# First layer of a two-branch attention encoder: the products of the third and fourth head pair spread over the steps in another way, and rotated blocks transposed at the end of a step

### What does this kernel compute?

```python
for l in range(DEPTH):
    h = rmsnorm(x, norm_g[l])
    proj = jnp.einsum('bsd,de->bse', h, w_in[l])
    qa, ka, va, za, qb, kb, vb, zb, ga, gb = jnp.split(proj, split_idx, axis=-1)
    ya = chunked_relbias_attention(heads(qa), heads(ka), heads(va), rel_bias[l])
    ya = jnp.einsum('bse,ed->bsd', ya * jax.nn.silu(za), w_a_out[l])
    qbr, kbr = rope(heads(qb), positions), rope(heads(kb), positions)
    yb = sliding_window_sink_gqa(qbr, kbr, heads(vb), sinks[l])
    yb = jnp.einsum('bse,ed->bsd', yb * jax.nn.silu(zb), w_b_out[l])
    merged = jax.nn.sigmoid(ga) * ya + jax.nn.sigmoid(gb) * yb
    x = x + jnp.einsum('bsd,de->bse', merged, w_out[l])
return rmsnorm(x, final_g)
```

### Which lines change?

The keys, values and queries of the third and fourth pair (index 2 and 3) are put into other steps: the third pair's pieces, with four of the eight value pieces of the second half between them, into steps 9 to 17, the fourth pair's with the other four into steps 20 to 27. Those of the second pair end one step earlier, KV and the first half of QB run in steps 28 to 36. The steps of some weight splits move with them. In a step of the first layer `turn` now comes after the transposes and value products of the units.

```diff
@@ -185,12 +185,10 @@
-spread(0, k_pieces(0, 1) + q_pieces(1), 0, 8, KC - 1)
-spread(0, k_pieces(0, 2) + q_pieces(2), 10, 18)
-spread(0, v_pieces(0, 1, [0, 1, 2, 3]), 20, 22)
-spread(0, v_pieces(0, 1, [4, 5]) + k_pieces(0, 3, [0]) + v_pieces(0, 1, [6]) + k_pieces(0, 3, [1]) + v_pieces(0, 1, [7]) +
-       k_pieces(0, 3, [2]) + q_pieces(3), 23, 28)
-spread(0, kv_pieces(0) + qb_pieces(0, 0), 30, 37)
+spread(0, k_pieces(0, 1) + q_pieces(1), 0, 7, KC - 1)
+spread(0, k_pieces(0, 2) + v_pieces(0, 1, [0, 1, 2, 3]) + q_pieces(2), 9, 17)
+spread(0, k_pieces(0, 3) + v_pieces(0, 1, [4, 5, 6, 7]) + q_pieces(3), 20, 27)
+spread(0, kv_pieces(0) + qb_pieces(0, 0), 28, 36)
 spread(0, qb_pieces(0, 1), 40, 44)
@@ -267,7 +265,7 @@
-for n, s in ((6, 2), (7, 4), (8, 8), (9, 12), (10, 19), (11, 24), (12, 26), (13, 27), (14, 30), (15, 32), (16, 37), (17, 38),
+for n, s in ((6, 3), (7, 6), (8, 9), (9, 12), (10, 15), (11, 20), (12, 26), (13, 27), (14, 29), (15, 31), (16, 37), (17, 38),
@@ -923,13 +921,13 @@
                     for n, first, end in FILL[l].get(s, ()):
                         piece(n, first, end)
-                    if l == 0:
-                        for n in staged_at(l, s - 1):
-                            turn(n)
                     if 0 <= s - LAG_T < len(units):
                         tr(units[s - LAG_T])
                     if 0 <= s - LAG_V < len(units):
                         av(units[s - LAG_V])
+                    if l == 0:
+                        for n in staged_at(l, s - 1):
+                            turn(n)
```

### What does the profiler show before the change?

How to read it: one execution, slowest core, us unless ns; L and a number is a source line. 1 busy time by engine, 2 the same in 40 slices (tenths; PEclk the granted TensorE clock), 3 DMA queues, 4 the chain that set the end, 5 groups by cost and what they waited for, 6 DMA issues and landing times.

```text
span 846.9 us, 13726 instructions; the slowest of 8 cores (834.5 to 846.9 us)
## 1 busy us (share of the span) xinstructions
PE 762.4 (90%) x5444; PEld 747.9 (88%) x5444; DVE 421.2 (50%) x989; ACT 302.3 (36%) x729; POOL 358.2 (42%) x314
## 2 busy tenths in 40 slices
PE   3899989899899688999999999999998998788696
PEld 3899989899799688999999999999998987778685
DVE  4765766544566576777611111112137355576732
ACT  3534656434344444555311111112122342455412
POOL 1314533324321454668645445443633254367800
PEclk9999999899899799999999999999999999999999
DMA  8224242102001121112123222226122334254770
GB/s 256 96 86 155 74 139 68 41 17 76 25 3 49 50 74 52 50 52 61 65 75 100 75 75 76 75 75 233 63 71 81 130 109 166 84 186 151 249 273 26
DMA packets 25264, 81.75 MB, mean 97 GB/s; under 512 B 3792, under 2 KB 3792, under 8 KB 25200
## 3 DMA queue, kind: packets, MB, share of 16 engines
q1 hardware_dynamic: 25200, 80.86, 28.7%
HBM read 80.28 MB, written 5.82 MB: 102 GB/s over the span
## 4 chain that ended last, share of the span: by engine, by line
PE 72%; DVE 16%; ACT 6%; issue 3%; DMA 1%; SPq 0%; DVEq 0%; ACTq 0%
PE acc L780 19%; PE acc L781 19%; PE acc L782 19%; DVE w_lo L1354 2%; PE acc L891 2%; PE acc L1034 2%; PE acc L906 2%; PE acc L1023 2%; DVE s L1446 1%; PE acc L912 1%; PE acc L866 1%; PE acc L861 1%; DMA w_raw<-weights 1%; ACT w_hi L1066 1%; ACT pt L1174 1%
## 5 line engine op out<-in xcount | busy, mean ns | idle before, releaser
L684 POOL TENSOR_TENSOR w_lo<-w_raw,w_hi 128x1024 fp32r<-128x1024 f32 x79 | 192.7, 2439 | 6.6
L780 PE MATMUL acc<-hTb,w_hi 128*128 128x320 f32 x576 | 179.8, 312 | 5.9 <-DVE qb L1389 5.1
L781 PE MATMUL acc<-hTb,w_hi 128*128 128x320 f32 x576 | 179.2, 311 | 0.0
L782 PE MATMUL acc<-hTb,w_lo 128*128 128x320 f32 x576 | 179.1, 311 | 0.0
L678 POOL TENSOR_SCALAR w_hi<-w_raw 128x1024 fp32r<-128x1024 f32 x79 | 88.3, 1118 | 181.6 <-DMA w_raw<-weights 174.8
L780 PE MATMUL acc<-w_hi,hTb 128*128 128x256 f32 x424 | 125.3, 295 | 9.6 <-DVE hTb L1347 9.4
L782 PE MATMUL acc<-w_hi,hTb 128*128 128x256 f32 x424 | 123.7, 292 | 0.0
L781 PE MATMUL acc<-w_lo,hTb 128*128 128x256 f32 x424 | 123.6, 292 | 0.0
L780 PEld LDWEIGHTS acc<-hTb,w_hi 128*128 128x128 f32 x576 | 109.5, 190 | 6.4 <-issue 6.3
L733 POOL TENSOR_SCALAR s<-s,small 128x640 f32<-128x640 f32 (+1 forms) x48 | 37.7, 786 | 176.9 <-DVE small L1463 176.9
L781 PEld LDWEIGHTS acc<-hTb,w_hi 128*128 128x128 f32 x576 | 109.3, 190 | 0.0
(11 more groups left out here) (193 smaller groups left out, 1581.8 us busy)
## 6 DMA issues: line engine op xcount, KB each, us to landing
w_raw<-weights SPq DMA_DIRECT2D x112, 512.0 KB, 4.3
bias<-bias_dram SPq DMA_DIRECT2D x16, 320.0 KB, 4.1
xt<-x SPq DMA_DIRECT2D x8, 512.0 KB, 13.5
bias_dram<-ext_dram SPq DMA_DIRECT2D x1, 2560.0 KB
xr<-x SPq DMA_DIRECT2D x5, 512.0 KB, 6.4
wx_raw<-weights SPq DMA_DIRECT2D x4, 512.0 KB, 7.5
bias_dram<-ext_dram SPq DMA_DIRECT2D x1, 1600.0 KB
norm_row<-norm_g SPq DMA_DIRECT2D x2, 512.0 KB, 5.8
```

The lines of the kernel that those rows point to most:

```text
L684: pool.tensor_tensor(lo, raw, hi.bitcast(F32), ALU.subtract).then_inc(lo_pool, 1)
L780: pe.matmul(dst, stat[0], mov[0], start=first, stop=False)
L781: pe.matmul(dst, stat[0], mov[1], start=False, stop=False)
L782: return pe.matmul(dst, stat[1], mov[0], start=False, stop=last)
```

### How long did it take before?

| what | value |
|---|---|
| median of 3 runs (lowest, highest) | 850.43 us (843.76, 860.96) |
| profiled execution, its own time | 848.67 us |
| span of its slowest core (all cores 834.5 to 846.9) | 846.9 us |
| PE busy, of the span | 762.4 us, 90% |
| DVE, POOL, ACT busy | 421.2, 358.2, 302.3 us |
| the chain that ended last | PE 72%, DVE 16%, ACT 6%, issue 3% |

### What did the forecast say?

TensorE was taken to bound the kernel in the first layer, so only its pauses and clock could change. Terms: 17 us less, 12 more, so 5 to 6 us faster than 850.4; predicted 845 us, from 835 to 856.

### What happened to the run time?

Run time went down by 0.86%.

The changed kernel takes 841.47 us (median), the kernel before in the same runs 850.82 us; the ratio is 0.9914, with a 95% interval of 0.9889 to 0.9938. That is 7.3 us faster (0.0086 x 850.8), where 5 to 6 us had been forecast. The medians, which lie 9 us apart, take in every run; the ratio leaves out the runs that were some per cent longer, mostly with a lower clock on one die, as happens with either kernel. The slowest core's span fell from 846.9 to 839.6 us.

A forecast was written before the change was run, and what follows sets the result against it.

The forecast's parts named there:

- The added wait: Step 12: TensorE waits for GpSimd's split of its second weight block, about 6.5 us with handovers, 9 with the lower clock.
- the five links: Chain in step 12: maximum 0.81, exponential 0.83, probabilities 0.80, high part 1.05, low part 2.40 us; 5.9 us.
- The late transposes: Seven waits for the rotated block, 11.7 us, get a step's transposes and value products ahead: 7 us saved, 8 with clock.
- The waits for the queries: Scores of a new pair wait for VectorE, 8.1 us in four waits; about 1.5 kept, about 9 saved with the clock.
- the fourth pair's wait: Fourth pair's scores: the queries now end two filled steps ahead of their use, so its 4 us should vanish.
- The small terms: Steps 18 and 37 lose their products, 2 us added; the split ahead of step 28 may be late by 1 us.
- the spread without its wait: Products in new steps, step 12's wait left out: about 9 us saved at the queries, 2 and 1 us added.

### Why was the prediction right, and where its terms were off?

The forecast was 845 us, 5 to 6 us faster; 7.3 us were measured. The main cause of the measured outcome: moving the rotated blocks' transposes behind the other TensorE work of a step takes 7 to 9 us out of the first layer, and the new spread of the products takes out 8 to 10, but gives 9 us back through one wait of 6.98 us on GpSimd and the lower clock after it. With the transposes back in their old place the changed kernel was at 1.0009 of the kernel before; with the transposes moved alone it was at 0.994; with GpSimd's split of the awaited weight block two steps earlier the changed kernel went from 0.9914 to 0.9794.

- **The added wait (forecast 6.5 us, 9 with the lower clock): right.** GpSimd splits the second value block at the end of step 12, behind the probabilities of that step, and the change lets TensorE ask for it in step 12. The wait was 6.98 us, and step 12 took 14.1 us; with the split in step 10 it took 4.8. That is 9.3 us, of which about 2.4 are the clock: the 24 value products behind the wait took 5.27 us, and 2.88 us without it. It could be read ahead of the run because three things stood together: the program's order on GpSimd, the step in which the product first appears, and the durations of the five links.

- **The late transposes (forecast 7 us, 8 with the clock): right in kind and nearly in size.** The waits for the rotated block fell from 11.7 to 4.6 us, so 7.1 us. Moved alone, the transposes shortened the steps in which the rotated blocks and the next ones run (30 to 46) by 7.3 us, and put back in the changed kernel they lengthened them by 8.5. What is left of the waits (1.86 and 1.45 us in step 37) lies in a step that has no projection products to cover VectorE's rotation.

- **The waits for the queries (forecast 8.1 us of waits, all but 1.5 removed, 9 gained with the clock): the sum of the waits came near by luck, the placing was wrong.** The forecast took two long waits, at the third and the fourth pair. In the trace of the kernel before there are four: 0.30 (first pair), 1.93 (second), 1.90 (third) and 3.95 us (fourth). The groups of that kernel from 112 to 156 us have one row for the first score product of a step (busy, mean ns, idle time before it):

```profile
L861 PE MATMUL acc<-k,q 128*128 128x384 f32 x11 | 4.2, 381 | 3.8 <-DVE q L1376 3.8
```

Its 3.8 us belong to two pair switches, one at each end of the stretch, and not to one. The third pair gained nothing: in place of its wait stands one of 1.88 us a step earlier, for the low part of the probabilities, in steps that had lost their products (1.5 us had been kept for it). The second pair's wait, which the forecast did not have, went. So 5.9 us of waits went (3.95 and 1.93), where the forecast had 6.6, a part of them in another place.

- **Why the fourth pair's wait went: right.** The forecast put it down to the distance between the last query product and the first score. In the changed kernel VectorE still makes eight low parts of 0.49 us in a row for the fourth pair, but they are done 5.4 us before the scores start, and no wait stands at step 30. With the products spread evenly but ended one step later, so that the distance was the old one, a wait of 1.94 us came back. It was not the old 3.95, because then only one query piece ended in the last step and four low parts were left. What these 1.94 us cost in the whole is not shown: steps 0 to 59 got 1.2 us longer, less than the cores differ among themselves, and in the same run a wait for a late split ahead of step 28 (1.67 us on core 4 in the kernel without this edit) went and the KV and QB products moved.

- **The small terms (forecast 2 us for steps without products, 1 us for a late split): near, but not isolated.** The split ahead of step 28 was late by 0.84 us. Waits of 1.88 and 1.76 us stand in the steps 19 and 39, which have no projection products; the first is the one named above for the third pair. No run changes these steps alone.

- **The sum.** The forecast had 6 us saved by the spread without its wait (9 less, 3 more), 8 by the transposes, and 9 lost by the wait: 5 us in all. Over steps 0 to 59, mean of the cores, the spread without its wait saved 7.9 us with the transposes in their old place (305.9 us before, 307.3 with the spread, 9.3 of that the wait's) and 10.2 with the transposes late (299.2 without the spread, 289.0 with it and with the split in step 10). The transposes saved 6.7 us moved alone and 9.2 in the changed kernel. Either way of adding gives 7.8 us there (10.2 + 6.7 - 9.1 or 7.9 + 9.2 - 9.3), and 7.3 were measured in the whole time. The term that was too small is the spread's, by 2 to 4 us. The rows point to the clock behind the waits for the queries, for which the forecast had 2.4 us (9 less 6.6). These are the three stretches that hold the switches to the second, third and fourth pair on core 4, before:

```profile
100.00:120.00 20.00, 17.01 (x108) 16.39 (x107) 14.86 (x40) 11.13 (x28) 6.72 (x7) 0.91 0.33 92
140.00:160.00 20.00, 17.72 (x113) 17.12 (x112) 13.69 (x38) 11.44 (x29) 7.68 (x8) 0.84 0.13 43
220.00:240.00 20.00, 17.72 (x121) 17.72 (x122) 10.04 (x29) 6.55 (x17) 5.70 (x5) 0.83 0.00 1
```

and after:

```profile
100.00:120.00 20.00, 19.89 (x138) 19.36 (x137) 15.76 (x42) 12.48 (x31) 8.66 (x7) 1.00 0.14 45
160.00:180.00 20.00, 17.82 (x120) 16.86 (x119) 13.46 (x36) 10.06 (x25) 7.41 (x8) 1.00 0.15 44
220.00:240.00 20.00, 20.00 (x167) 20.00 (x165) 13.92 (x41) 9.10 (x25) 10.02 (x9) 1.00 0.00 1
```

A granted clock of 0.91, 0.84 and 0.83 over 20 us is 1.8, 3.2 and 3.4 us of full clock lost, 8.4 in all; this is an upper estimate, as part of it may fall into the waits themselves. After, this core lost none there (five other cores had 0.91 in the middle stretch). No run separates this part from the rest of the spread.

The clock side of the wait: the products after the long wait start 0.213 us apart at 256 columns, and 0.120 us in the kernel with the earlier split, which has no wait there. The Trainium skill, in "TensorE: Matmul & The Clock Gate", section "Wait — 56ns, not 53.3ns?", gives a spacing of the columns over 1.2 GHz for the low clock, which is 0.213 us and agrees, and of the columns over 2.4 GHz plus 2.5 ns for the full one, 0.109 us; here 0.120 was measured, which decides. Estimated from the page's two figures the loss on 24 products is 2.5 us; the traces show 2.4.

### What carries over to other kernels?

When products move to an earlier step, follow every operand back through the engine that makes it and look at where in that engine's program order it is made: a split that was eight steps early became one that was late, and cost about as much as the move gained. Price such a wait as the sum of its links, and then add what TensorE's clock takes after it. A total of waits is not a wait: list them one by one with their step before giving them to causes, and ask how far ahead of its use the last piece of work ends and how many pieces end in the same step.

### What was not expected of the hardware?

Waits of the same length cost different amounts through the clock. In the kernel before, a wait of 1.90 us at step 20 was followed on core 4 by products 0.21 us apart until 160.3 us, 6 us after its end. In the changed kernel a wait of 1.88 us stands at step 19 on all eight cores, with the same instructions around it. On three of them (core 4 is one) the granted clock was 1.00 throughout the stretch from 160 to 180 us, and step 20 took 6.6 us; on the other five it was 0.91, and step 20 took 8.1 to 8.2 us. In the same way step 12 took 13.7 us on one core and 14.7 on another, while steps without a pause agree to 0.1 us (11.5 us for steps 13 to 16 on all eight cores before). So a pause's price has a spread of a microsecond or more that no row of a single core shows.
